# Hybrid decoder step on one core: the sample rows of the result stored in one transfer of 256 KB instead of two of 128 KB

**Trace summary.** The page is one execution under the profiler, slowest core; times in us unless marked ns, Lnnn a source line. Parts: engine busy times, 40 slices in busy tenths (PEclk is TensorE's granted clock), DMA queues, the critical chain, the costliest instruction groups (busy, mean ns, idle before and its releaser), DMA issues.

```text
span 1220.5 us, 18272 instructions
## 1 busy us (share of the span) xinstructions
PE 1195.2 (98%) x7824; PEld 576.9 (47%) x7824; DVE 446.8 (37%) x966; ACT 260.2 (21%) x636; POOL 43.6 (4%) x101
## 2 busy tenths in 40 slices
PE   8999999999999999999999999999999999999996
PEld 6776777745333444444443444444443444343332
DVE  3366766754313233333233232323332323222324
ACT  3114534522220211111111112111111111111213
POOL 8000110100000000000000000000000000000000
PEclk9999999999999999999999999999999999999999
DMA  9732202498999999999999999999999999999996
GB/s 285 180 105 70 76 6 72 126 400 323 424 428 428 406 428 429 427 432 423 428 429 429 433 431 430 429 431 430 432 431 428 433 430 431 429 430 425 425 424 231
DMA packets 48939, 436.09 MB, mean 357 GB/s; under 512 B 11461, under 2 KB 26888, under 8 KB 31450
## 3 DMA queue, kind: packets, MB, share of 16 engines
q1 hardware_dynamic: 47812, 431.87, 85.8%
q0 software_dynamic: 960, 3.02, 0.8%
q10 hardware_dynamic: 86, 0.02, 0.0%
HBM read 430.01 MB, written 4.89 MB: 356 GB/s over the span
## 4 chain that ended last, share of the span: by engine, by line
PE 84%; DMA 14%; DVE 1%; issue 0%; ACT 0%; SPq 0%; DVEq 0%
PE bank L1586 30%; PE bank L1620 15%; PE bank L891 10%; DMA ring<-in_w_gate_up 9%; PE bank L1561 7%; PE bank L1657 4%; PE bank L1358 3%; DMA ring<-in_w_down 3%; PE bank L1611 2%; DMA mix<-in_w_gate_up 2%; PE bank L1648 1%; PE bank L1110 1%; PE bank L878 1%; PE bank L924 1%; PE bank L1087 0%; PE bank L1688 0%
## 5 line engine op out<-in xcount | busy, mean ns | idle before, releaser
L1586 PE MATMUL bank<-ring,mix 128*64 128x512 f32 x1504 | 344.0, 597 | 4.5 <-DMA ring<-in_w_gate_up 4.4
L1586 PEld LDWEIGHTS bank<-ring,mix 128*64 128x64 f32 x1504 | 101.6, 136 | 203.3 <-issue 197.7
L1620 PE MATMUL bank<-ring,mix 128*64 128x512 f32 x736 | 168.2, 598 | 1.2 <-DMA ring<-in_w_down 1.2
L2903 DVE TENSOR_TENSOR hTb<-bank,w2a 128x512 f32<-128x512 f32 x32 | 22.1, 691 | 369.0 <-PE bank L1611 369.0
L891 PE MATMUL bank<-hTb,ring 128*128 128x328 f32 (+1 forms) x416 | 123.1, 447 | 0.5 <-issue 0.3
L2154 ACT ACTIVATE mix<-bank,nf 128x256 f32<-128x256 f32 x64 | 26.9, 471 | 449.7 <-PE bank L1561 449.7
L1586 PE MATMUL bank<-mix 128*64 128x512 f32 x496 | 111.4, 595 | 3.4 <-DMA mix<-in_w_gate_up 3.3
L2956 DVE TENSOR_TENSOR mix<-mix,bank 128x512 f32<-128x512 f32 x70 | 48.2, 689 | 158.0 <-PE bank L1657 158.0
L891 PEld LDWEIGHTS bank<-hTb,ring 128*128 128x128 f32 x416 | 77.1, 191 | 33.6 <-issue 2.6
L1620 PEld LDWEIGHTS bank<-ring,mix 128*64 128x64 f32 x736 | 49.4, 136 | 90.4 <-issue 84.4
L1586 PEld LDWEIGHTS bank<-mix 128*64 128x64 f32 x496 | 35.3, 137 | 72.9 <-issue 70.3
(11 more groups left out here) (445 smaller groups left out, 1135.1 us busy)
## 6 DMA issues: line engine op xcount, KB each, us to landing
ring<-in_w_gate_up SPq DMA_DIRECT2D x30, 4096.0 KB, 25.3
ring<-in_w_gate_up SPq DMA_DIRECT2D x34, 2048.0 KB, 16.1
ring<-in_w_down SPq DMA_DIRECT2D x15, 4096.0 KB, 27.8
mix<-in_w_gate_up SPq DMA_DIRECT2D x10, 4096.0 KB, 25.9
ring<-in_w_down SPq DMA_DIRECT2D x13, 2048.0 KB, 16.5
mix<-in_w_gate_up SPq DMA_DIRECT2D x11, 2048.0 KB, 15.0
mix<-in_w_down SPq DMA_DIRECT2D x5, 4096.0 KB, 28.6
ring<-in_w_in SPq DMA_DIRECT2D x14, 1024.0 KB, 5.6
```

The costliest lines, as they stand in the source:

```text
L1586: last_ = mm(b_[64 * half:64 * half + 64, :].rearrange("s (p q) -> s p q", q=4), toks, cols[:, half], start=(c == 0), stop=(c == KT - 1))
L1620: last_ = mm(b_[r:r + 64, :], lhs, w[:, o:o + NCOL], start=(j == 0 and q == 0), stop=(j == 1 and q == 3))
L2903: v.tensor_tensor(halves(gg), halves(banks[3][:, :]), bias(e, 0), ALU.add).then_inc(S("g1"), 1)
```

**Old kernel.**

| | before |
|---|---|
| median of 3 runs | 1221.89 us (1221.87 to 1221.96) |
| the profiled execution's own time | 1222.59 us |
| its span | 1220.5 us |
| granted TensorE clock, mean | 0.998 |
| PE busy | 1195.2 us (98%) |
| DVE busy | 446.8 us (37%) |
| ACT busy | 260.2 us (21%) |
| POOL busy | 43.6 us (4%) |
| chain that ended last | PE 84%, DMA 14%, DVE 1% |
| moved over the span | HBM read 430.01 MB, written 4.89 MB |

**Reference program.**

```python
x = x + mixed @ w_out[l]
hf = rmsnorm(x, norm_ffn[l]).reshape(B * T, D_MODEL)
x = x + moe_ffn(hf, w_router[l], b_router[l], w_gate_up[l], b_gate_up[l], w_down[l], b_down[l]).reshape(B, T, D_MODEL)
...
return rmsnorm(x, norm_final), ...      # y_prompt (1, 256, 1024), y_sample (8, 8, 1024), float32
```

**Modification.** The sample tile is stored by one transfer instead of two. The destination, 64 rows of 1024 columns, is seen as (g, r, d) = 2 x 64 x 512 elements; the source is the whole tile of 128 partitions x 512. The final wait counts three stores of results where it counted four; `LATE` is 8, the stores of states counted by the same semaphore.

```diff
             sync.wait_ge(S("y_done"), 3)
-            for g in range(2):
-                sync.dma_start(outs[:, 512 * g:512 * g + 512], yrow[2][64 * g:64 * g + 64, :]).then_inc(S("y_out"), 16)
-            sync.wait_ge(S("y_out"), 16 * (4 + LATE))
+            sync.dma_start(outs.rearrange("r (g d) -> g r d", g=2), yrow[2]).then_inc(S("y_out"), 16)
+            sync.wait_ge(S("y_out"), 16 * (3 + LATE))
```

**Effect.** About level: a run takes 0.39% more time than it did.

| | before | after |
|---|---|---|
| median (5 runs each) | 1221.90 us (1221.87 to 1223.04) | 1226.99 us (1226.63 to 1229.19) |
| ratio, 95% interval | | 1.0039 (1.0029 to 1.0050) |
| the profiled execution's own time | 1222.59 us | 1226.63 us |
| its span | 1220.5 us | 1224.4 us |
| end of the last DVE instruction to end of span | 3.38 us | 8.39 us |

The kernel is slower by 5.1 us. The last line of the table comes from the start and duration of DVE's last instruction: 1220.5 - (1216.37 + 0.75) before, and 1224.4 - (1215.26 + 0.75) after. It grew by 5.01 us. The two spans differ by only 3.9 us because all work before the tail ended 1.11 us earlier in this execution; over the six traces of this case the last DVE instruction ends anywhere from 1215.21 to 1217.12 us. Each tail is read from one trace.

A forecast was written before the change was run, and what follows sets the result against it. PE and the weight stream bound the kernel nearly to the end, then the sample stores' landing; 6.5 us on two engines from 1218.5 us plus 0.7 us put the span 5.2 us longer, so 1227.1 us, between 1221.5 and 1231.0 us.

The forecast's parts named there:

- The landing of the sample stores sets the end: At the kernel's end, only the prompt rows' stores overlap the sample stores, so every microsecond of their landing counts in full.
- The transfer is dealt out along its slowest dimension: Merged sample store: destination's slowest dimension is g, of size two, so only two of 16 engines carry it.
- The rival: Merged store dealt out by 128 source partitions over all 16 engines, about 1221.5 us; chance of within 0.2% was 0.22.
- 131 KB per engine take 6.5 us: Merged store's bytes on each of two engines: 4.9 us at the prompt rows' rate, 9.2 us at the sample rows'.
- The sum: End of kernel: 6.5 us from 1218.5 us, plus 0.7 us, gives 1225.7 us, 5.2 us above the 1220.5 us span.
- The merge itself saves at most 0.3 to 0.5 us: Final sample stores: one issue of about 0.5 us and one completion removed, partly hidden while prompt rows drain.

**Why the prediction was right.**

The main cause of the 5.1 us is that the merged store runs on two DMA engines instead of sixteen. While it ran the DMA share was 0.13, and the stretch from the last VectorE instruction to the end of the program grew from 3.38 to 8.39 us, by 5.01 us. Of the small records that each engine leaves once per store, the merged store left two. When the same 256 KB went in one store whose destination had sixteen instead of two as slowest dimension, that stretch was 3.47 us, the store left sixteen small records, and the time was that of the kernel before (ratio 1.0000, 0.9990 to 1.0009). The mechanism was forecast rightly. That the number came out within 0.2 us is in part luck, in the rate and in the runs, as said below.

- **The landing of the sample stores sets the end, so every microsecond counts in full.** Right. SyncE's last wait was 7.3 us after the change, 1.8 us before, and the program ends right behind that wait. The medians differ by 5.09 us and the tails by 5.01 us, but that the two agree so closely is chance: the two profiled executions differ by 4.04 us in their own times, and a later set of 31 runs of the kernel before had a median of 1223.03 us instead of 1221.90 us.
- **The transfer is dealt out along its slowest dimension, so only two of 16 engines carry it.** Right, shown by the share of 0.13, by 34 small records where there were 64, and by the same store with four as its slowest dimension (36 records, share 0.25, tail 6.56 us) and with sixteen (48 records, tail 3.47 us). The rule of the Trainium skill, "DMA: Bandwidth & Descriptors", section "Why a DMA increments its semaphore by 16 and not by 1", was the basis: the largest number up to 16 that divides the slowest dimensions of both sides, and one completion from each engine that takes part. These traces agree at 2, 4 and 16 on the destination's side; the source's side was never the smaller one here. The rival, that the 128 source partitions alone decide and all 16 engines carry the store, is ruled out: the source was the same in these three.
- **131 KB per engine take 6.5 us, chosen between 4.9 us at the prompt rows' rate and 9.2 us at the sample rows'.** The bytes moved from 1217.4 to 1223.6 us, 6.2 us. The choice of a middle was a guess, and its closeness is luck, since neither rate holds throughout: once running, an engine moves 25 GB/s (51 GB/s for two; 2.62 us less of tail when the store had 65.5 KB less per engine), close to the faster rate, but for the first 1.6 us the pair moved 24 GB/s together. The slower rate, 14 GB/s per engine, was read from a drain of 1.3 us in all. That fits such a first stretch and not a long transfer; no run tests this directly.
- **The sum: 5.2 us on 1221.89 us, 1227.1 us.** Measured 1226.99 us. Before the bytes of the samples stand 1.4 us from the last VectorE instruction on, in which the prompt rows drain, in both kernels; after them 0.7 us in the kernel before and 0.8 us in the kernel after. So 1.4 + 6.2 + 0.8 = 8.4 us is the whole tail. With the 9.2 us at the sample rows' rate the sum would have given 1229.8 us; the upper end of the range, 1231.0 us, rests on no term.
- **The merge itself saves at most 0.3 to 0.5 us, so spread over 16 engines the time would be about 1221.5 us.** This saving, which is no term of the 1227.1 us, came out smaller. With sixteen as slowest dimension the tail was 3.47 us against 3.38 us, no gain. The saved issue is hidden, since the prompt rows still drain for 1.2 to 1.4 us after the last VectorE instruction in every kernel. Only when the 256 KB went to one contiguous piece of the output did the tail fall to 2.89 us, and there most of the gain over scattered pieces is in the bytes: they took about 0.95 us instead of 1.4 us.

Left open: why the first stretch of a store of scattered pieces is slow. It is there in all scattered forms (with sixteen as slowest dimension, 176 GB/s and less for four slices of 0.14 us before 278 to 337 GB/s), longest with four (2.4 us at 33 GB/s), and not seen with the contiguous destination. No run separates scattered writing from the making of the transfer's pieces.

**What to carry to other kernels.**

Before merging stores, or turning one into a three-dimensional pattern, look at the slowest dimension: a small one in the destination (here 2) left fourteen of 16 engines idle, while the bytes were the same. In the profile a transfer on k engines shows as a DMA share near k/16 while it runs alone, and with k small records instead of 16. The merge of the two stores at the very end saved nothing when it was spread over 16 engines (tail 3.47 us against 3.38 us), since the data of the stores ahead of it was still draining; 0.49 us were gained only with a contiguous destination, which the folded sample tile, with all first halves of the rows ahead of all second halves, doesn't have here.

**What the runs showed of the hardware that was not expected.**

- Each of the two engines moves 2 KB pieces to memory at 25 GB/s once running, and the prompt rows move at 27 GB/s per engine with all sixteen busy: the two get no faster by the other fourteen being idle.
- A store of 128 rows whose destination is contiguous was issued in 0.33 us; 128 pieces at a stride took 0.58 to 0.62 us, and 64 pieces at a stride 0.50 to 0.60 us. In these stores the issue follows the shape more than the count.
- With the same 64 KB per engine, the tail was 6.56 us on four engines and 5.77 us on two (which had half the pieces in total). The difference lies in the slow first stretch: 2.4 us with four engines, 1.4 us with two.
